# Seven mixer steps inside tiles of the input projection, and GpSimd's remainders in half-length instructions

**Trace summary.** One profiled execution on the slowest core, in us unless ns is written; L12 is line 12 of the kernel. 1 busy time (PEld: TensorE's weight loads), 2 busy tenths in 40 slices (PEclk: granted clock), 3 DMA queues, 4 the chain that ended last, 5 costly groups with the idle time before them and its releaser, 6 DMA issues.

```text
span 1672.3 us, 20940 instructions
## 1 busy us (share of the span) xinstructions
PE 1301.0 (78%) x8460; PEld 781.4 (47%) x8460; DVE 520.1 (31%) x945; ACT 478.5 (29%) x725; POOL 233.1 (14%) x101
## 2 busy tenths in 40 slices
PE   8989999999999999999666665656666666665665
PEld 5877788879998988854111111111111111111111
DVE  4864577437668456622000000000000000000001
ACT  5853556436564534731001000000100000010001
POOL 0000000029877654400000000000000000000000
PEclk9999999999999999999988789879877988987987
DMA  7846322168545552297999999999999999999997
GB/s 273 340 151 237 116 101 102 51 209 286 186 140 188 212 180 101 102 371 329 429 428 428 430 428 428 430 428 428 430 428 428 430 428 428 430 428 428 429 428 289
DMA packets 94063, 524.01 MB, mean 313 GB/s; under 512 B 8073, under 2 KB 32161, under 8 KB 66097
## 3 DMA queue, kind: packets, MB, share of 16 engines
q1 hardware_dynamic: 93665, 522.61, 77.1%
q10 hardware_dynamic: 336, 0.54, 0.1%
HBM read 522.08 MB, written 1.05 MB: 313 GB/s over the span
## 4 chain that ended last, share of the span: by engine, by line
DMA 46%; PE 43%; DVE 7%; ACT 3%; issue 1%; POOL 0%; SPq 0%; DVEq 0%; ACTq 0%
DMA ring<-in_w_down 24%; DMA ring<-in_w_up 22%; PE ps L732 6%; PE ps L736 6%; PE ps L733 6%; PE ps L956 5%; PE ps L1299 4%; PE ps L978 3%; PE ps L1323 3%; PE ps L1195 2%; PE ps L716 1%; DVE arena L2195 1%; PE ps L790 1%; PE ps L886 1%; ACT ring_r L1396 1%
## 5 line engine op out<-in xcount | busy, mean ns | idle before, releaser
L1299 PE MATMUL ps<-ring,arena 128*32 128x512 f32 x1984 | 285.7, 713 | 170.8 <-DMA ring<-in_w_up 123.2
L1758 POOL TENSOR_TENSOR ring_r<-ring,ring_r 128x1024 fp32r<-128x1024 f32 (+1 forms) x96 | 231.5, 2434 | 469.7 <-ACT ring_r L1396 469.7
L732 PE MATMUL ps<-arena_r,ring_r 128*128 128x258 f32 (+3 forms) x960 | 288.2, 300 | 6.3 <-POOL ring_r L1758 3.0
L736 PE MATMUL ps<-arena_r,ring_r 128*128 128x258 f32 (+3 forms) x960 | 281.0, 293 | 0.0
L1323 PE MATMUL ps<-ring,arena 128*32 128x512 f32 x944 | 154.6, 788 | 101.2 <-DMA ring<-in_w_down 95.1
L1299 PEld LDWEIGHTS ps<-ring,arena 128*32 128x32 f32 x1984 | 61.0, 120 | 364.0 <-DMA ring<-in_w_up 184.6
L732 PEld LDWEIGHTS ps<-arena_r,ring_r 128*128 128x128 f32 x960 | 183.0, 191 | 15.2 <-issue 8.8
L736 PEld LDWEIGHTS ps<-arena_r,ring_r 128*128 128x128 f32 x960 | 182.1, 190 | 2.9
L733 PE MATMUL ps<-arena_r,ring_r 128*128 128x256 f32 (+2 forms) x608 | 180.4, 297 | 0.0
L1396 ACT ACTIVATE ring_r<-ring 128x1024 fp32r<-128x1024 f32 (+1 forms) x122 | 126.0, 1037 | 40.0 <-PE ps L733 21.0
L1760 POOL TENSOR_TENSOR arena<-arena 128x512 f32<-128x512 f32 x1 | 1.3, 1320 | 965.4 <-ACT arena L1744 965.4
(11 more groups left out here) (410 smaller groups left out, 1469.2 us busy)
## 6 DMA issues: line engine op xcount, KB each, us to landing
ring<-in_w_gate SPq DMA_DIRECT2D x64, 2048.0 KB, 26.1
ring<-in_w_down SPq DMA_DIRECT2D x62, 2048.0 KB, 26.2
ring<-in_w_up SPq DMA_DIRECT2D x60, 2048.0 KB, 24.6
ring<-in_w_in SPq DMA_DIRECT2D x20, 2048.0 KB, 11.4
ring<-in_w_ada SPq DMA_DIRECT2D x12, 2048.0 KB, 8.8
ring<-in_ffn_w_up SPq DMA_DIRECT2D x22, 1024.0 KB, 7.9
ring<-in_w_out SPq DMA_DIRECT2D x6, 2048.0 KB, 8.0
ring<-in_ffn_w_down SPq DMA_DIRECT2D x4, 2048.0 KB, 8.3
```

What stands on the lines that cost most here:

```text
L732: pe.matmul(o, hi[:, k, :], r_(xhi(k0 + k)), start=first and k == 0, stop=False)
L736: mm = pe.matmul(o, lo[:, k, :], r_(xhi(k0 + k)), start=False, stop=last and k == nk - 1)
L1299: mm = pe.matmul(ps[32 * j:32 * j + 32, half, :], xs[:, kt, :], wk[:, 512 * j:512 * j + 512], start=kt == 0, stop=kt == KT - 1)
L1758: pool.tensor_tensor(r_(w), w, f_(rounded(c)), ALU.subtract).then_inc(ev("w_lo"), 1)
```

**Starting point.**

| | before |
|---|---|
| median of 3 runs | 1672.78 us (1668.72 to 1674.48) |
| profiled execution | 1674.11 us, span 1672.3 us |
| TensorE matmuls | 1301.0 us busy (78%), 8460 instructions |
| VectorE | 520.1 us (31%) |
| ScalarE | 478.5 us (29%) |
| GpSimd | 233.1 us (14%), 101 instructions |
| chain that ended last | DMA 46%, PE 43%, DVE 7%, ACT 3%, issue 1% |
| mean granted TensorE clock | 0.915 |

**Task.**

```python
def first_block(x, meta_tokens, ...):
    h = jnp.concatenate([meta, x], axis=1)              # 272 tokens x 1024
    u = rmsnorm(h, norm1_w[l])
    proj = u @ w_in[l]                                  # 1024 -> q, f, i, g, z, xbc, dt
    hg_q, hg_f, hg_i, hg_g, m2_z, m2_xbc, m2_dt = jnp.split(proj, PROJ_SPLITS, axis=-1)
    out_a = hgrn2_mixer(hg_q, hg_f, hg_i, hg_g, lbs[l], hg_norm_w[l])
    out_b = mamba2_mixer(m2_z, m2_xbc, m2_dt, ...)
    h = h + jnp.concatenate([out_a, out_b], axis=-1) @ w_out[l]
    h = h + conv_glu_ffn(rmsnorm(h, norm2_w[l]), ...)
...
def mamba2_mixer(z, xbc, dt_pre, ...):
    a_cum = jnp.cumsum(ac, axis=2)
    cb = jnp.einsum('bnigs,bnjgs->bnijg', cc, bc)
    y_diag = jnp.einsum('bnijgh,bnjghp->bnighp', cb[..., None] * l_mat, xc)
    u = jnp.einsum('bnjgs,bnjghp->bnghps', bc, xc * decay_to_end[..., None])
    _, y_off = lax.scan(step, s0, xs)
    y = y_diag + jnp.moveaxis(y_off, 0, 1)
...
def second_block(x, c, ctx, ...):
    ...
    ffn_x = _expert_choice_ffn(hx2, w_router[i], b_router[i], w_gate[i], w_up[i], w_down[i])
```

**Modification.** Seven mixer steps are no longer placed ahead of a projection tile but inside one, after some of its blocks: `m2_turn(0)` after six blocks of tile 17, `m2_states(0)` and `m2_states(1)` after four of tiles 18 and 25, `m2_heads(0)` after two and `m2_spread(1)` after seven of tile 21, `m2_spread(3)` after four of tile 28, and `hgrn(32)`, the first HGRN turn, after four of tile 32. GpSimd makes each remainder in two instructions over half of the blocks each, and TensorE waits for the second half only when it comes to it.

```diff
                 if c < len(SPLIT):
                     pe.wait_ge(ev("in_lo"), 1 + c + KT * (c > 0))
                 else:
-                    pe.wait_ge(ev("w_lo"), c - len(SPLIT) + 1)
+                    pe.wait_ge(ev("w_lo"), 2 * (c - len(SPLIT)) + 1)
                 hi, lo = r_(rounded(c)), r_(chunks[c][1])
                 nk = hi.shape[1]
                 for k in ks or range(nk):
+                    if c >= len(SPLIT) and k >= nk // 2 and (ks or k == nk // 2):
+                        pe.wait_ge(ev("w_lo"), 2 * (c - len(SPLIT)) + 2)
...
-                if j in (17, 24):
-                    m2_turn((17, 24).index(j))
-                if j in (18, 25):
-                    m2_states((18, 25).index(j))
-                if j in (21, 23, 28, 30):
+                if j == 24:
+                    m2_turn(1)
+                if j in (23, 28, 30):
                     m2_heads((21, 23, 28, 30).index(j))
-                if j in (19, 21, 26, 28):
+                if j in (19, 26):
                     m2_spread((19, 21, 26, 28).index(j))
-                hgrn(j)
+                if j != 32:
+                    hgrn(j)
...
+                def products(k0, k1):
+
                     if j in SPLIT:
-                        continue
-                    if j == 32 and k == 6:
-                        turn_mod(1)
-                    if j == 0:
-                        pe.wait_ge(ev("u_full"), k + 1)
-                    mm = pe.matmul(o[:, 0:T], w[:, k, :], uT[:, k, :], start=k == 0, stop=k == KT - 1)
+                        return split_products(f"i{j}", o[:, 0:T], lambda k: uin(0, k), lambda k: uin(1, k), first=k0 == 0, last=k1 == KT,
+                                              x_ready=1 if j == SPLIT[0] else None, ks=range(k0, k1), ready="in_lo")
+                    for k in range(k0, k1):
+                        if j == 0:
+                            pe.wait_ge(ev("u_full"), k + 1)
+                        mm = pe.matmul(o[:, 0:T], w[:, k, :], uT[:, k, :], start=k == 0, stop=k == KT - 1)
+                    return mm
+
+                if j == 17:
+                    products(0, 6)
+                    m2_turn(0)
+                    mm = products(6, KT)
+                elif j in (18, 25):
+                    products(0, 4)
+                    m2_states((18, 25).index(j))
+                    mm = products(4, KT)
+                elif j == 21:
+                    products(0, 2)
+                    m2_heads(0)
+                    products(2, 7)
+                    m2_spread(1)
+                    mm = products(7, KT)
+                elif j == 28:
+                    products(0, 4)
+                    m2_spread(3)
+                    mm = products(4, KT)
+                elif j == 32:
+                    products(0, 4)
+                    hgrn(j)
+                    products(4, 6)
+                    turn_mod(1)
+                    mm = products(6, KT)
+                else:
+                    mm = products(0, KT)
                 done(mm)
...
                 pool.wait_ge(ev("w_hi"), c + 1)
-                pool.tensor_tensor(r_(w), w, f_(rounded(c)), ALU.subtract).then_inc(ev("w_lo"), 1)
+                hi, mid = f_(rounded(c)), w.shape[1] // 2
+                pool.tensor_tensor(r_(w[:, 0:mid, :]), w[:, 0:mid, :], hi[:, 0:mid, :], ALU.subtract).then_inc(ev("w_lo"), 1)
+                pool.tensor_tensor(r_(w[:, mid:, :]), w[:, mid:, :], hi[:, mid:, :], ALU.subtract).then_inc(ev("w_lo"), 1)
```

More of the change, by code:

```diff
@@ L944, in _ @@
                     weights(u_in[n])
-                if j in SPLIT:
-                    mm = split_products(f"i{j}", o[:, 0:T], lambda k: uin(0, k), lambda k: uin(1, k),
-                                        x_ready=1 if j == SPLIT[0] else None, ready="in_lo")
                 w = kcols(u_in[n], m)
-                for k in range(KT):
+                def products(k0, k1):
                     if j in SPLIT:
-                        continue
-                    if j == 32 and k == 6:
-                        turn_mod(1)
-                    if j == 0:
-                        pe.wait_ge(ev("u_full"), k + 1)
-                    mm = pe.matmul(o[:, 0:T], w[:, k, :], uT[:, k, :], start=k == 0, stop=k == KT - 1)
+                        return split_products(f"i{j}", o[:, 0:T], lambda k: uin(0, k), lambda k: uin(1, k), first=k0 == 0, last=k1 == KT,
[31 more added lines that the diff above has]
+                    mm = products(0, KT)
                 done(mm)
```

**Outcome.**

| | before | after |
|---|---|---|
| median of 4 runs | 1673.63 us (1668.72 to 1676.29) | 1653.66 us (1652.81 to 1654.44) |
| span of the profiled execution | 1672.3 us | 1651.0 us |
| TensorE busy | 1301.0 us | 1300.5 us |
| VectorE busy | 520.1 us | 502.3 us |
| GpSimd busy | 233.1 us, 101 instructions | 255.0 us, 197 instructions |

The account below looks back on a forecast made before the run. TensorE was taken to bound the kernel up to about 720 us, then the expert weight stream. Stops 6.0, clock 1.0 and GpSimd 1.0 made 8.0 us, less 1 us allowed: 7.0 us faster, 1666 us, range 1659 to 1672.

Parts of the forecast that it names:

- the way to the end: Expert weight stream after about 720 us: what the front saves moves the whole stream forward, nearly one for one.
- The stops: Input projection, before mixer steps: 7.5 us of TensorE waits covered by split products, less 1.5 us, leaving 6.0 us.
- waits that return: Projection mixer steps: the distance to the next step shrinks, so 1.5 us of the saved waiting is taken back.
- The clock: Before the second spread: some 24 products 0.23 us apart instead of 0.13, about 2.4 us; 1.0 us credited.
- GpSimd: Its two stops of TensorE, 3.0 us, should shrink by 1 us, as the first half comes 1.2 us sooner.
- The fixed part of an instruction: GpSimd remainders: about 0.1 us paid 96 times more, about 11 us on an engine idle most of the span.
- The strongest way to the other side: Up-projection: half-length subtractions fall behind, TensorE waits about 0.1 us for each of 96 chunks: 1676 us; slower 0.05.
- The allowance of 1 us: DVE and ScalarE chains get their inputs no sooner, so 1 us is taken off the 8.0 us sum.

**Why the prediction was wrong.**

The forecast was 7 us faster (1666 us, range 1659 to 1672); the kernel took 1653.66 us, 20 us faster, outside the range. The direction and the way to the end were right, two terms of the sum were far too small, and a cause was missing.

**The main cause.** About 13 us of the 20 lie in the input projection: 6.6 us of TensorE's stops before mixer steps are gone, and with them, in this pair of traces, about 5.5 us lost to products at half clock, which came behind such stops. About 8 us lie behind it and come from the half-length GpSimd instructions, most of it because VectorE's operations on SBUF operands alone are held up while a GpSimd instruction runs. With GpSimd's part alone the kernel gained 7.9 us between the last HGRN step and the second block's output projection; with the steps alone it gained 13.0 us between the first turn and the last HGRN step.

**The stops: right.** The prediction took 7.5 us of waits, gave 1.5 back for waits that return, and kept 6.0. Measured, the waits before turn, states, spreads, heads and first HGRN turn fell from 8.4 us to 1.8 us (0.9 us of the 8.4, before the heads, were not in its sum). That they return in part where the distance between steps shrinks was right too: 0.5 us before the states, 0.7 before the spreads, 0.6 before the HGRN turn. About 1 us more came on top: 13.1 us less 6.6 and 5.5. Part of it may be, only worked out, that a product starts every 0.13 us but ends 0.29 us after it starts, so each stop costs some 0.16 us more than the idle time that the profile shows; seven stops became four, which makes 0.5 us. The rest stays open.

**The clock: mis-sized, 1.0 us against 5.5.** The prediction saw one spell, 24 products 0.23 us apart instead of 0.13 (2.4 us), and credited less than half of it. It called the stop in front of it the longest; that one lasted 1.7 us, and the longest, 2.0 us before the first turn, had no such products behind it. The second spell was in the same chain of waits and wasn't read: 32 product starts of tiles 28 and 29 took 10.58 us where two such tiles take 7.53, 3.05 us. Neither spell is in the trace after the change. That they hang on where the steps stand was tested, with one execution each: with the two steps of tile 21 back ahead of it, TensorE stopped for 1.7 and 0.5 us, the granted clock read 0.50 from 115 to 120 us, half of full speed and so the 1.2 GHz level, and the last HGRN step came 5.1 us later; with the step of tile 28 back, a stop of 0.7 us was followed by a clock of 0.50 for 6 us, and 3.4 us were lost. Putting a step back also puts its small products next to those of another step, so these runs do not tell the stop from its neighbourhood. The Trainium skill, in "TensorE: Matmul & The Clock Gate", "What's actually happening", says that a gate lets through half of the pulses unless the array has lately been busy; the levels in these rows, 1.00 and 0.50, agree.

Not every stop is followed by a fall: before the change the stop of 2.0 us before the first turn left the clock at 1.00, and with the same order of TensorE's instructions in the projection another execution (of the kernel with GpSimd's part alone) lost clock there, at 0.73, less near 119 us, and none at 163 us; it was 4.5 us ahead by the last HGRN step, of which only 0.5 us are shorter stops. With the steps inside and GpSimd's instructions whole, an execution lost 2.0 us to a spell at 85 to 95 us at stops that left the clock at 1.00 in the changed kernel. So 5.5 us is what this pair of traces shows, and not a fixed price.

**GpSimd: a cause missing, 1.0 us against 8.** The prediction counted what GpSimd costs TensorE directly: two waits, 3.0 us, that shrink by 1 us (two waits with the first half 1.2 us sooner would by its own reading give up to 2.4). It took the shorter instruction for a matter of its own latency. But GpSimd also slows VectorE. A 128x256 addition takes 0.42 us with GpSimd idle and 2.0 to 2.6 us beside one of its 2.4 us instructions; beside the half-length ones it takes 1.0 to 1.5 us.

On the chain before the change stand three VectorE instructions of 4.93 us together, then one of 2.30 us, then ScalarE's rounding, 1.05 us, then GpSimd's remainder, 2.38 us, then TensorE: VectorE's delay comes back to TensorE through the rounding and the remainder, and in one wait of 0.8 us straight from VectorE, which frees a PSUM bank late. The operations of the first kind there, eight in all, had a median of 2.07 us and have 1.50 us with half-length instructions, also where TensorE waits for both halves. TensorE waits 6.7 us less between 200 and 720 us: 3.0 us for GpSimd, 2.7 us in two waits for VectorE and 1.0 us in small ones. The kernel with half-length instructions for which TensorE waits as a pair kept 6.8 of the 8.0 us, so the earlier start on the first half, the only effect that the prediction named, is worth some 1.2 us, and that is within what single executions differ by.

That VectorE is held up fits the Trainium skill, "SBUF — State Buffer", "SBUF: two separate sides", which says that VectorE, in an operation with two SBUF inputs, and a GpSimd operation that reads SBUF lock a shared pair of ports for a whole instruction, and the loser waits. Here the additions with one operand in PSUM stay at 0.42 us throughout.

**What should have cost and did not.** The fixed part of an instruction was put at 0.1 us, 11 us in all, from the 768- and the 1024-column forms. GpSimd is busy for 22 us more with 96 more instructions, 0.23 us each. TensorE saw none of it: its waits on GpSimd went from 3.0 us to none. The strongest way to the other side, 0.1 us of TensorE waiting for each chunk, did not happen.

**The allowance of 1 us** for VectorE and ScalarE, which get their inputs no sooner, was not needed. **The way to the end: right.** A lead of 21.1 us at the second block's output projection is 21.3 us at the last expert product. It did not hold as well in the two kernels with a step put back: 16.0 us became 13.3, and 17.7 became 15.8, for a reason that was not looked for.

What stays open is the exact split of the 20 us. By time alone the steps gave 9 us (ratio 0.9946) and the half lengths 12 us (0.9927); by the traces 13 and 8. The spells at the lower clock that fell elsewhere in the two traced executions, 2.0 and 1.5 us in the one and some 4 us fewer in the other, account for the difference in them; each kernel has one trace, and with the half lengths alone five executions spread from 1659.49 to 1668.63 us.

**What to carry to other kernels.**

Where VectorE and GpSimd both work on SBUF beside a busy TensorE, look for one VectorE form with very different durations (0.42 and 2.6 us here) before pricing a GpSimd instruction by its own waits: the stretched additions here lasted about as long as one GpSimd instruction (2.0 to 2.6 us beside 2.4, 1.0 to 1.5 beside 1.3), and shorter pieces may pay even when they cost GpSimd time. A product block that is ready costs nothing to run in front of a step that is not, so put such a step inside a tile; and price a stop of TensorE together with the products behind it, read at both clocks over the whole stretch, not with its idle time alone.

**What the runs showed of the hardware that was not expected.**

- GpSimd is held up in turn: beside a 128x2048 VectorE instruction of 2.99 us, a 128x384 GpSimd subtraction took 3.06 us, where its neighbours took 1.19 us.
- A stop of TensorE as short as 0.7 us was followed by some 6 us at a granted clock of 0.50, while a stop of 2.0 us in another execution was followed by 1.00. The same order of TensorE's instructions in the projection differed by 4.5 us between two executions, mostly by where the lower clock fell.
